# A transformer layer on eight cores: MLP weights as a bf16 copy in scratch DRAM, streamed per token block

### What is the reference?

```python
def conv_ffn(h, w_up, ffn_w, ffn_b, w_down):        # w_up (1024, 5632), w_down (2816, 1024)
    u = depthwise_conv(h @ w_up, ffn_w, ffn_b)      # width 3, centred
    gate, val = jnp.split(u, 2, axis=-1)
    return (jax.nn.silu(gate) * val) @ w_down
...
x = x + gt1 * (jnp.concatenate([y_na, y_cv], axis=-1) @ w_out[l])
...
h2 = modulate(rms_norm(x, g_norm2[l]), sh2, sc2)
x = x + gt2 * conv_ffn(h2, w_up[l], ffn_conv_w[l], ffn_conv_b[l], w_down[l])
return rms_norm(x, g_final)
```

### What does the change do?

Both MLP weights are cast from f32 to bf16 once, DRAM to DRAM, by transfers on the GpSimd queue that are issued around convolution and attention. `w_up` is laid out by chunk on the host. In the MLP the order of the loops turns round: for each token block all 22 chunks are gone through, and the up-projection weights of each chunk are streamed from the scratch copy (512 KB each, 110 times) on the SyncE queue into a ring of five buffers. `w_down` stays in SBUF as a whole, loaded in two halves during the output-projection stage and scaled by VectorE chunk by chunk. The hidden activations of all 22 chunks are kept for 1024 tokens, and the down-projection sums over all chunks in PSUM. The residual goes to scratch DRAM tile by tile and is loaded back for the final addition.

```diff
-FF_GROUPS = [4, 4, 4, 4, 3, 3]
+NRING = 5
+HRING = 1024
...
-    wup_d = din("w_up", [D, 2 * DFF])
+    wup_d = din("w_up", [NFC, 128, 2048])
     fcw_d = din("fcwT", [128, 44, 3])
     fcb_d = din("fcbT", [128, 44])
     wdn_d = din("w_down", [DFF, D])
+    wups_d = nc.dram_tensor("wup_s", [NFC, 128, 2048], BF16, kind="Internal").ap()
+    wdns_d = nc.dram_tensor("wdn_s", [DFF, D], BF16, kind="Internal").ap()
+    xs_d = nc.dram_tensor("x_s", [NOWN * 128, D], F32, kind="Internal").ap()
...
+            def cast_up(i):
+                kb.dma(POOL, d_cu[i], wups_d[2 * i:2 * i + 2].rearrange("c p n -> p c n"),
+                       wup_d[2 * i:2 * i + 2].rearrange("c p n -> p c n"), writes=[cuB[i]])
+
+            def cast_down(i):
+                h = DFF // 2
+                kb.dma(POOL, d_cd[i], wdns_d[i * h:(i + 1) * h, :].rearrange("(c p) n -> p c n", p=128),
+                       wdn_d[i * h:(i + 1) * h, :].rearrange("(c p) n -> p c n", p=128), writes=[cdB[i]])
+
+            for i in range(7):
+                cast_up(i)
...
             woutB.w = (d_wout.sem, d_wout.n)
+            for i in range(7, NFC // 2):
+                cast_up(i)
+            for i in range(2):
+                cast_down(i)
...
-            def load_group(gi):
-                j0, n = gstart[gi], FF_GROUPS[gi]
-                s = gi % 2
-                kb.dma(POOL, d_wg[s], wupg[s][0][:, :, 0:n * 128], wup_v[:, :, j0 * 128:(j0 + n) * 128],
-                       writes=[wB[s][0]])
-                kb.dma(POOL, d_wv[s], wupv[s][0][:, :, 0:n * 128], wup_v[:, :, DFF + j0 * 128:DFF + (j0 + n) * 128],
-                       writes=[wB[s][1]])
-                kb.dma(POOL, d_wd[s], wdn[s][0][:, 0:n, :],
-                       wdn_d[j0 * 128:(j0 + n) * 128, :].rearrange("(c p) n -> p c n", p=128),
-                       writes=[wB[s][2]])
...
+            W_lo = Arena(Y_END, XM_END)
+            wdn, _ = sb(W_lo, "wdn", [128, NFC, D], BF16)
+            wdnB = [Buf() for _ in range(2)]
+            uring = [sb(W_lo, f"ur{i}", [128, 2, 8, 128], BF16) for i in range(NRING)]
...
+            up_seq = [(b_, j_) for b_ in range(len(FF_BLOCKS)) for j_ in range(NFC)]
+
+            def load_up(k):
+                if k < len(up_seq):
+                    j = up_seq[k][1]
+                    t_, b_ = uring[k % NRING]
+                    kb.dma(SP, d_ur[k % NRING], t_[:].rearrange("p a c n -> p (a c n)"), wups_d[j],
+                           reads=[cuB[j // 2]], writes=[b_])
+
+            def load_down(i):
+                h = NFC // 2
+                kb.dma(SP, d_wd[i], wdn[:, i * h:(i + 1) * h, :],
+                       wdns_d[i * h * 128:(i + 1) * h * 128, :].rearrange("(c p) n -> p c n", p=128),
+                       reads=[cdB[i]], writes=[wdnB[i]])
+
+            def scale_down(j):
+                bb = wdnB[j // (NFC // 2)]
+                kb.op(DVE, lambda: nc.vector.tensor_tensor(wdn[:, j, :], wdn[:, j, :], gt2b[:], ALU.mult),
+                      reads=[bb, gt2bB], writes=[bb])
...
+                xm_t, xm_b = xm[t % 3]
                 kb.op(DVE, lambda: nc.vector.tensor_tensor(
-                    xm[:, t, :], PSBIG[:, pb0 * 512:pb0 * 512 + 1024], x_t[:, :], ALU.add),
-                    reads=[PSB[pb0], PSB[pb0 + 1], x_b], writes=[xm_t[t]])
-                p2 = norm2_tile(xm[:, t, :], xm_t[t], 128, t, (1 + t * 128, 1 + (t + 1) * 128), h2_t[t + 1])
+                    xm_t[:], PSBIG[:, pb0 * 512:pb0 * 512 + 1024], x_t[:, :], ALU.add),
+                    reads=[PSB[pb0], PSB[pb0 + 1], x_b], writes=[xm_b])
+                kb.dma(SP, d_xs[t % 3], xs_d[t * 128:(t + 1) * 128, :], xm_t[:], reads=[xm_b], writes=[xsB[t]])
+                p2 = norm2_tile(xm_t[:], xm_b, 128, t, (1 + t * 128, 1 + (t + 1) * 128), h2_t[t + 1])
                 sa_, sb_, sc_ = p2
                 sa_()
                 if t == 0:
                     halo_fns[1]()
                 if t == 1:
                     halo_fns[2]()
-                if t == 11 and stop_after >= 4:
-                    scale_group(0)
+                if t == 1:
+                    for k_ in range(2):
+                        load_up(k_)
+                if t == 3:
+                    for k_ in range(2, NRING):
+                        load_up(k_)
+                if t in (5, 7):
+                    load_down((t - 5) // 2)
+                if t >= 10:
+                    scale_down(2 * (t - 10))
+                    scale_down(2 * (t - 10) + 1)
...
+            def load_x(t):
+                o_t, o_b = ot[t % 4]
+                kb.dma(SP, d_xl[t % 4], o_t[:], xs_d[t * 128:(t + 1) * 128, :], reads=[xsB[t]], writes=[o_b])
+
+            def down_half(t, half):
+                sl_ = t % NSLOT
+                pb = 4 + (2 * t + half) % 4
+                for i in range(NFC):
+                    kb.op(PE, lambda: nc.tensor.matmul(PS[pb][:, :], hid[:, i, sl_ * 128:(sl_ + 1) * 128],
+                                                       wdn[:, i, half * 512:(half + 1) * 512],
+                                                       start=(i == 0), stop=(i == NFC - 1)),
+                          reads=[hidB[sl_], wdnB[i // (NFC // 2)]], writes=[PSB[pb]], mark=(i == NFC - 1))
+                o_t, o_b = ot[t % 4]
+                hs = slice(half * 512, (half + 1) * 512)
+                kb.op(DVE, lambda: nc.vector.tensor_tensor(o_t[:, hs], PS[pb][:, :], o_t[:, hs], ALU.add),
+                      reads=[PSB[pb], o_b], writes=[o_b])
+                if half == 1:
+                    ss_t, ss_b = ssq3[bi_of[t] % 2]
+                    c_ = col_of[t]
+                    kb.op(ACT, lambda: nc.scalar.activation(sq3[:], o_t[:], AF.Square, accum_out=ss_t[:, c_:c_ + 1]),
+                          reads=[o_b], writes=[sq3B, ss_b])
...
+                for t in ts:
+                    def fin(t=t, c_=col_of[t]):
+                        o_t, o_b = ot[t % 4]
+                        kb.op(DVE, lambda: nc.vector.scalar_tensor_tensor(
+                            o_t[:], o_t[:], rs_t[:, c_:c_ + 1], gfb[:], ALU.mult, ALU.mult),
+                            reads=[o_b, rs_b, gfbB], writes=[o_b])
+                        kb.dma(SP, d_ot[t % 4], out_d[t * 128:(t + 1) * 128, :], o_t[:], reads=[o_b])
+                    fin_q.append(fin)
...
-                if not last:
-                    k_ = acc_i[0]
-                    acc_i[0] += 1
-                    tmp_t, tmp_b = ot[k_ % 3]
-                    kb.op(ACT, lambda: nc.scalar.copy(tmp_t[:], psum2),
-                          reads=[PSB[pb0], PSB[pb0 + 1]], writes=[tmp_b])
-                    kb.dma(POOL, d_acc[k_ % 8], xm[:, t, :], tmp_t[:], reads=[tmp_b, xm_t[t]], writes=[xm_t[t]],
-                           accum_op=ALU.add)
...
+            for k, (bi, j) in enumerate(up_seq):
+                o0, no = FF_BLOCKS[bi]
+                ncol = no + 2
+                t_lo = max(o0 - 1, 0) // 128
+                t_hi = min((o0 + no) // 128, NOWN - 1)
+                hb = [h2_t[0]] + h2_t[1 + t_lo:2 + t_hi] + ([h2_t[NOWN + 1]] if o0 + no == NOWN * 128 else [])
+                q = k % 2
+                u_t, u_b = uring[k % NRING]
+                bg, bv = 2 * q, 2 * q + 1
+                for gv, pb in ((0, bg), (1, bv)):
+                    for kc in range(8):
+                        kb.op(PE, lambda: nc.tensor.matmul(PS[pb][:, 0:ncol], u_t[:, gv, kc, :],
+                                                           h2T[:, kc, o0:o0 + ncol], start=(kc == 0), stop=(kc == 7)),
+                              reads=hb + [u_b], writes=[PSB[pb]], mark=(kc == 7))
+                load_up(k + NRING)
...
+                if bi == 0 and j < 10:
+                    scale_down(12 + j)
+                if fin_q:
+                    fin_q.pop(0)()
+                if pend and j >= 2 and j % 2 == 0:
+                    t_, h_ = pend.pop(0)
+                    down_half(t_, h_)
+                    if not pend:
+                        finish_tiles([x_ for x_ in bi_of if bi_of[x_] == bi_of[t_]])
+                if bi > 0 and j in (0, 4, 8, 12) and (t_x := 3 * (bi - 1) + j // 4) < t_done:
+                    load_x(t_x)
+                if j == NFC - 1:
+                    assert not pend
+                    t_new = (o0 + no) // 128
+                    pend = [(t_, h_) for t_ in range(t_done, t_new) for h_ in range(2)]
+                    t_done = t_new
+            for t_ in sorted({t_ for t_, _ in pend}):
+                load_x(t_)
+            for t_, h_ in pend:
+                down_half(t_, h_)
+                if h_ == 1:
+                    finish_tiles([t_])
+                elif fin_q:
+                    fin_q.pop(0)()
```

More of the change, by code:

```diff
@@ L172, in build @@
         d_xh = dsem("d_xh")
-        d_wg = [dsem(f"d_wg{i}") for i in range(2)]
-        d_wv = [dsem(f"d_wv{i}") for i in range(2)]
+        d_cu = [dsem(f"d_cu{i}") for i in range(NFC // 2)]
+        d_cd = [dsem(f"d_cd{i}") for i in range(2)]
```

(162 more changed lines are left out.)

29 lines of the change are left out of this document (3 added, 26 removed).

### Where does the old version spend its time?

How to read it: one execution, slowest core, us unless ns; L and a number is a source line. 1 busy time by engine, 2 the same in 40 slices (tenths; PEclk the granted TensorE clock), 3 DMA queues, 4 the chain that set the end, 5 groups by cost and what they waited for, 6 DMA issues and landing times.

```text
span 1213.8 us, 22163 instructions; the slowest of 8 cores (1192.0 to 1213.8 us)
## 1 busy us (share of the span) xinstructions
PE 982.9 (81%) x7504; PEld 591.6 (49%) x7504; DVE 711.3 (59%) x1174; ACT 661.0 (54%) x991; POOL 261.7 (22%) x276
## 2 busy tenths in 40 slices
PE   0145989888589993868799799999989999979772
PEld 0124444445378883757645454544545555535331
DVE  3233434523735446798749976566567557555777
ACT  1011544646135655978855565655656666646664
POOL 1200111000000003000000045444445445525210
PEclk9986999999789996999989899999999999989998
DMA  8998764612000004000096076695695694886323
GB/s 111 135 190 126 140 126 81 157 39 86 1 2 1 1 2 69 3 2 2 3 190 175 35 105 117 118 170 110 116 168 114 114 167 94 142 155 131 78 104 139
DMA packets 67857, 115.97 MB, mean 96 GB/s; under 512 B 4633, under 2 KB 44705, under 8 KB 67746
## 3 DMA queue, kind: packets, MB, share of 16 engines
q0 software_dynamic: 58512, 86.03, 43.6%
q1 hardware_dynamic: 9234, 28.53, 6.8%
HBM read 101.47 MB, written 8.39 MB: 91 GB/s over the span
## 4 chain that ended last, share of the span: by engine, by line
PE 52%; DMA 17%; DVE 11%; ACT 10%; issue 9%; SPq 1%; DVEq 0%; ACTq 0%; POOL 0%; POOLq 0%
PE psbig L1074 9%; PE psbig L1078 8%; PE psbig L740 8%; DMA sb_xm<-sb_ot 7%; PE psbig L1026 7%; DMA sb_wm<-w_mod 5%; PE psbig L954 3%; PE psbig L524 2%; PE psbig L514 2%; PE psbig L529 2%; ACT sb_pT L655 2%; PE psbig L650 2%; DMA sb_bst<-btab 2%; DMA sb_win<-w_in 1%; PE psbig L542 1%
## 5 line engine op out<-in xcount | busy, mean ns | idle before, releaser
L1097 POOL TENSOR_TENSOR sb_hid<-sb_sl,sb_vl 128x410 bf16<-128x410 f32 (+1 forms) x110 | 135.2, 1229 | 299.2 <-DVE sb_vl L1092 173.8
L1026 PE MATMUL psbig<-sb_wdn,sb_hid 128*128 128x512 bf16 x704 | 165.7, 388 | 35.1 <-ACT sb_ot L1035 18.3
L1074 PE MATMUL psbig<-sb_h2T,sb_wupg 128*128 128x412 bf16 (+1 forms) x880 | 175.2, 343 | 7.6 <-DVE sb_gl L1092 7.6
L1078 PE MATMUL psbig<-sb_h2T,sb_wupv 128*128 128x412 bf16 (+1 forms) x880 | 171.5, 338 | 0.0
L1089 DVE SCALAR_TENSOR_TENSOR sb_gl<-psbig,sb_fcw,sb_gl 128x410 f32<-128x410 f32 (+1 forms) x110 | 70.9, 644 | 150.3 <-ACT sb_gl L1085 148.7
L740 PE MATMUL psbig<-sb_uT,sb_dg 128*128 128x256 bf16 (+1 forms) x1116 | 116.6, 265 | 15.8 <-DVE sb_dg L623 12.6
L1026 PEld LDWEIGHTS psbig<-sb_wdn,sb_hid 128*128 128x128 bf16 x704 | 68.3, 99 | 123.9 <-issue 50.9
L1074 PEld LDWEIGHTS psbig<-sb_h2T,sb_wupg 128*128 128x128 bf16 x880 | 86.9, 99 | 82.2 <-issue 16.3
L655 ACT ACTIVATE sb_pT<-psbig 128x896 bf16<-128x896 f32 (+1 forms) x136 | 111.2, 928 | 18.5 <-PE psbig L650 9.7
L1078 PEld LDWEIGHTS psbig<-sb_h2T,sb_wupv 128*128 128x128 bf16 x880 | 86.2, 98 | 67.9 <-issue 1.3
L1035 ACT COPY sb_ot<-psbig 128x1024 f32<-128x1024 f32 x80 | 80.5, 1010 | 70.4 <-DMA sb_xm<-sb_ot 40.8
(11 more groups left out here) (143 smaller groups left out, 1458.3 us busy)
## 6 DMA issues: line engine op xcount, KB each, us to landing
sb_xm<-sb_ot POOLq DMA_DIRECT2D x80, 512.0 KB, 6.6
sb_wm<-w_mod POOLq DMA_DIRECT2D x24, 512.0 KB, 8.1
sb_xt<-x SPq DMA_DIRECT2D x19, 512.0 KB, 5.8
sb_xr<-x SPq DMA_DIRECT2D x16, 512.0 KB, 6.8
out<-sb_ot SPq DMA_DIRECT2D x16, 512.0 KB, 2.6
sb_wupg<-w_up POOLq DMA_DIRECT2D x4, 1024.0 KB, 14.9
sb_wupv<-w_up POOLq DMA_DIRECT2D x4, 1024.0 KB, 21.0
sb_wdn<-w_down POOLq DMA_DIRECT2D x4, 1024.0 KB, 25.5
```

The costliest lines, as they stand in the source:

```text
L1026: kb.op(PE, lambda: nc.tensor.matmul(PS[pb][:, :], hid[:, i, t * 128:(t + 1) * 128], wdn[s][0][:, i, half * 512:(half + 1) * 512], start=( ...
L1074: kb.op(PE, lambda: nc.tensor.matmul(PS[bg][:, 0:ncol], wupg[s][0][:, kc, i * 128:(i + 1) * 128], h2T[:, kc, o0:o0 + ncol], start=(kc == 0 ...
L1078: kb.op(PE, lambda: nc.tensor.matmul(PS[bv][:, 0:ncol], wupv[s][0][:, kc, i * 128:(i + 1) * 128], h2T[:, kc, o0:o0 + ncol], start=(kc == 0 ...
L1097: kb.op(POOL, lambda: nc.gpsimd.tensor_tensor(hid[:, i, o0:o0 + no], s_t[:, 0:no], v_t_[:, 0:no], ALU.mult), reads=[s_b, v_b], writes=[hid ...
```

### How long did it take before?

| | |
|---|---|
| time, median of 3 runs | 1210.23 us (1210.21 to 1215.29) |
| the profiled execution: its time, and the span of its slowest core | 1215.15 us, 1213.8 us |
| spans of the 8 cores | 1192.0 to 1213.8 us |
| TensorE busy (share of the span) | 982.9 us (81%) |
| VectorE, ScalarE, GpSimd busy | 711.3, 661.0, 261.7 us |
| the convolution steps of the MLP on VectorE (lines 1089 and 1092) | 440 operations, mean 639 to 645 ns |
| scaling of a 4-chunk group of `w_down` on VectorE (line 866) | 4.41 us |
| the output stores on the SyncE queue, 512 KB, from issue to landing | 2.6 us |
| read from HBM, written to it | 101.47 MB, 8.39 MB |

### Faster or slower?

Run time went up by 8.8%.

The changed kernel takes 1316.91 us (median of 10 runs) against 1210.7 us before (median of 10); the ratio is 1.0878, with a 95% interval of 1.0853 to 1.0903. Two of the ten runs of the changed kernel (1352.93 and 1390.94 us) fell into the chip's slower state, and the ratio leaves them out. The profiled execution's slowest core spans 1313.3 us, against 1213.8 us.

A forecast was written before the change was run, and what follows sets the result against it. It took TensorE to bound the MLP, VectorE its first block, and a load-addition-store loop the stage before. 1210 - 25 + 34 + 18 = 1237 us, plus 1 for casts, gave 1238 us, 80% range 1198 to 1275.

The forecast's parts named there:

- MLP, 25 us saved: MLP after the output projection: stays bound by TensorE with all matmuls kept, takes 492 us or 503 with clock losses, not 528.
- 18.3 us of waits: Old MLP: TensorE's waits for ScalarE copies and accumulating transfers, 18.3 us, which the change removes.
- the half-empty last group: End of the old MLP: sixteen output tiles crowded into the last group, TensorE busy 49 of 84 us; removed.
- drain: End of the kernel, after the four tiles of down-projection: forecast at 7 us.
- Load, addition and store as a loop, 34 us: Stage before the MLP: x's load waits behind the residual's store; 6 us a tile, 34 us more over 16 tiles.
- The weights in that stage, 18 us: Stage before the MLP: 8.4 MB of weights ahead of later x tiles, 24 us at 345 GB/s, 18 counted.
- ten scalings of `w_down` by VectorE: First MLP block: ten scalings of 1.1 us each, counted within that block's 79 us.
- The casts, 1 us: Convolution and attention: casts reading 35 MB run while DMA engines are nearly idle; 1 us, more if the barrier waits.

### Why the prediction missed

**The main cause.** The MLP became 24.6 us faster, and the work that feeds the new MLP cost 127 us ahead of it. In two places it made an engine wait for a transfer that it did not need yet or at all. VectorE stood 45.5 us in the convolution for weight casts that it never reads; with those casts taken out of its wait the convolution went from 169.5 back to 129.7 us (129.8 before). And each load of x was issued behind a store that waits for the tile before; with x issued two tiles ahead the output-projection stage went from 143.3 to 107.4 us. Both edits, with the later casts moved behind the first two preparations of q, took the kernel from 1.0878 to 1.0236 of the time before.

**MLP, 25 us saved: right.** It was argued from TensorE: the matmuls stay, 18.3 us of waits and the half-empty last group go. Measured were 24.6 us (512.6 + 12.5 us before, 492.9 + 7.6 after). The terms came out too: 73.9 us for the first block where 79 had been forecast, 93.8 us for each of the next four (92), 39.8 us without a gap for the last tiles' down-projection (38), and 7.6 us of drain (7). No run took the two savings, of the waits and of the last group, apart.

**Load, addition and store as a loop, 34 us: right.** It was forecast at 6 us a tile instead of 3.9. In the kernel after, the additions of the ten tiles without weights ahead of them came 5.9 to 6.9 us apart, most of them 6.1; over the fifteen intervals of the stage that is 33 us. Issuing x two tiles ahead gave back 36 us of the stage; some of that is wait behind weights, so it is not this term alone.

**The weights in that stage, 18 us: too small.** In the kernel after they cost 30 us: five tiles had to wait for weights issued ahead of their x, and their additions came 8.1 to 16.3 us after the one before, 60.7 us in all, where five of 6.1 us make 30.5. The prediction divided the bytes by the queue's rate, got 24 us, and set 6 of them off against slack. The two loads of x behind the halves of `w_down` alone took 13.9 us each instead of 4.1, 20 us more.

The sum also left out a cost that lay hidden: it put ten scalings of `w_down` by VectorE into the first MLP block but none of the other twelve into this stage. In the kernel after, VectorE did these twelve while it would have waited for x, and the chain of waits has 2.4 us of them. Once x was issued ahead they set the pace, at 6.1 us a tile. Then leaving all scalings out gave 11.5 us in this stage and 9.0 us in the MLP.

**The casts, 1 us: the step that failed.** The prediction said that they "run under convolution and attention, where the DMA engines are nearly idle". It priced them by the free time of the DMA engines and asked only whether they would be done by the barrier after attention. They were. What they cost was 61 us on the way: 40 us in the convolution by a wait in the kernel's own bookkeeping, 7.5 us because GpSimd issues six of them ahead of the preparation of q, and 13.6 us because attention runs slower beside them. Without the casts that run beside attention it took 136.4 us (135.6 before), and the way to q 16.6 us (16.7 before). By the times of the transfers in the trace, attention was slow because TensorE's instructions, which come by DMA too, came late; the last section has the numbers. The 40 us could have been read from the code: a tile in reused SBUF waits for all DMA semaphores at their count of that line, and the diff puts casts ahead of that line.

**The range** ended at 1275 us. With the casts' 61 us in place of 1, the sum of 1237 would have been 1297 us, and with 66.5 instead of 52 us for the output-projection stage 1311 us, against 1317 measured.

### What carries over to other kernels?

An idle DMA engine does not make a transfer free. For each transfer that a change adds, look for every wait that counts its semaphore (catch-all waits on reused memory and barriers above all), for what its issuing engine has to do behind it, and for what the engines beside it lose while it runs, down to the transfers of their instructions.

Where loads and stores are issued from one in-order engine, a store waits for its data and holds back every load behind it: issue loads ahead by the number of buffers. And a change that moves work out of a bound stage needs a budget for the stage that receives it, engine by engine, not by bytes alone.

### What did the runs show of the hardware?

**Attention lost 13.6 to 22 us beside casts from DRAM to DRAM, the convolution nothing.** Both ran with DMA engines that were busy for 0.84 to 1.01 of the time. With the casts issued just behind the first two preparations of q it took 155.4, 157.0 and 157.9 us in the three kernels that do so, instead of 135.6. In attention of the kernel after TensorE waited for "issue" (the profile shows no semaphore that it waited for) in seven pieces of up to 4.7 us, 20.9 us in all; in the timeline of the kernel after, around 540 us, it looks like this:

```profile
538.25 0.22 PE L692 MATMUL psbig<-sb_vaug,sb_pT 128*128 128x65 bf16 x2
541.23 0.22 PE L692 MATMUL psbig<-sb_vaug,sb_pT 128*128 128x65 bf16 x2 [2.76 <-issue]
```

TensorE stopped in the middle of the seven matmuls of one head, whose operands were there. What it lacked shows in the trace's records of single DMA transfers. The kernel's instructions come by DMA too, and one queue brings them in pieces of 16 KB:

```profile
q8 instruction: 63, 1.03, 0.3%
```

63 pieces for 15008 matmuls and weight loads are one piece for 238 of them, so these are taken to be TensorE's. In the gap above, such a piece moved from 538.79 to 539.80 us. It is so for all: the six kernels that cast beside attention have 291 gaps of over 1 us marked "issue" in attention on their 48 cores, and every one ended 0.80 to 1.59 us after such a piece had landed. The gaps also lie at the same eight places of the program on all of these cores, about 120 matmuls with their weight loads apart, which is one piece. The 16 cores without casts there (the kernel before, and the one without the later casts) have no such gap.

Counted in matmuls that TensorE had started since attention began, the first seven pieces had landed by these points on core 0:

| | 1 | 2 | 3 | 4 | 5 | 6 | 7 |
|---|---|---|---|---|---|---|---|
| before | 144 | 252 | 420 | 530 | 636 | 748 | 864 |
| after | 213 | 333 | 453 | 572 | 692 | 812 | 932 |

Before, each piece came well ahead of its use. Beside the casts TensorE had used up what it had, each time, and waited for the next. The transfer of a piece took about as long as before (0.9 to 1.6 us at a core's median beside the casts, 1.0 to 1.3 us before); what changed is when it began. The convolution uses a piece in 13 us (10 pieces in 130 us), attention in 8.5 us (16 in 135.6). In the convolution beside casts the first four pieces landed 44 to 54 matmuls later than in the kernel before (core 0, in the kernel without the later casts), still in time, and there was no wait for "issue". No run changed the transfers of instructions alone; that late instructions are the cause rests on these times and places. Why the pieces began late is not shown.

**The software queue's casts from DRAM to DRAM.** The seven 2 MB casts were issued from 321.5 us on and the last released its wait at 389.9 us: 14.7 MB read in 68 us, 215 GB/s, with half as much written.

**The full rate of the DMA engines.** While the weights are loaded beside x, with `w_down` on the other queue, the slowest core moved 334 and 343 GB/s in two stretches of 20 us at a full share; the eight cores moved 279 to 355 GB/s in them. The Trainium skill, "DMA: Bandwidth & Descriptors", section "Bandwidth", gives about 358 GB/s as what the memory grants one core with its neighbour streaming too; all of these rates lie below that, the highest just below.
